# Which rows of an expert's down weights a partition holds: rows 4p to 4p+3 instead of rows p, 128+p, 256+p and 384+p

## What was changed

The view of `w_e2` now splits each 512-row block as (p u k): partition p owns rows 4p to 4p+3; the first down slot of a block takes rows 4p and 4p+1, the second rows 4p+2 and 4p+3. Two rows of a partition that lie in one slot are now next to each other in memory. To match, transpose b of a block reads columns b, b+4, b+8, ... of `gate` instead of columns 128b to 128b+127. Sizes, counts, waits and the order of the work stay.

```diff
-        e2 = t["w_e2"].rearrange("a e (u k p) n -> (a e u) p k n", k=2, p=P)
+        e2 = t["w_e2"].rearrange("a e (c p u k) n -> (a e c) u p k n", u=2, k=2, p=P)
...
-                            load(M0 + 8 + u, e2[2 * EXP_CH * e + 2 * (j - 1) + u], slot2, more=q + 6 * (j - 1))
+                            load(M0 + 8 + u, e2[EXP_CH * e + (j - 1), u], slot2, more=q + 6 * (j - 1))
...
-                        load(M0 + 6 * EXP_CH - 2 + u, e2[2 * EXP_CH * e + 2 * (EXP_CH - 1) + u], slot2, more=q)
+                        load(M0 + 6 * EXP_CH - 2 + u, e2[EXP_CH * e + (EXP_CH - 1), u], slot2, more=q)
...
             def turn_e(want):
                 pe.wait_ge(e_gated, want)
                 for b in range(4):
-                    ins = pe.transpose(ps[:, 4, b * P:(b + 1) * P], gate[:, 0, b * P:(b + 1) * P], ident[:, :])
+                    ins = pe.transpose(ps[:, 4, b * P:(b + 1) * P], gate[:, 0, bass.ds(b, P, 4)], ident[:, :])
                 ins.then_inc(e_turned, 1)
```

## What the kernel has to compute

```python
D_MODEL, SEQ, N_EXPERTS, TOP_K, D_EXPERT = 1024, 256, 8, 2, 3584

def moe_swiglu(h, w_router, w1, w3, w2):
    ...
    for e in range(N_EXPERTS):
        y = y + combine[:, e:e + 1] * ((jax.nn.silu(xt @ w1[e]) * (xt @ w3[e])) @ w2[e])
    return y.reshape(B, S, D)
```

## The kernel as it stood

| What | Value |
|---|---|
| Time, median of 3 runs (lowest to highest) | 1779.52 us (1777.41 to 1780.32) |
| Span of the profiled execution | 1776.3 us |
| TensorE matmuls busy | 1727.1 us (97%) |
| VectorE busy | 1301.4 us (73%) |
| ScalarE busy | 1086.4 us (61%) |
| Share of TensorE in the chain that ended last | 93% |
| Packets of the main DMA queue | 202816, 456.69 MB |
| Loads of expert weights | 336 of 1024 KB, 6.8 us from issue to landing |

### One profiled run, no edit

One profiled execution on the slowest core, in us unless ns is written; L12 is line 12 of the kernel. 1 busy time (PEld: TensorE's weight loads), 2 busy tenths in 40 slices (PEclk: granted clock), 3 DMA queues, 4 the chain that ended last, 5 costly groups with the idle time before them and its releaser, 6 DMA issues.

```text
span 1776.3 us, 22459 instructions
## 1 busy us (share of the span) xinstructions
PE 1727.1 (97%) x8010; PEld 1398.2 (79%) x8010; DVE 1301.4 (73%) x1309; ACT 1086.4 (61%) x1039; POOL 5.1 (0%) x17
## 2 busy tenths in 40 slices
PE   7999999999999999899999999999999999999997
PEld 5877877888787787688788788788788788788785
DVE  6565655545656665588888888888888888888886
ACT  5356545334435654477677677677676777677674
POOL 0000000000000000000000000000000000000000
PEclk9999999999999999899999999999999999999999
DMA  9622435555553242399999899899899899999993
GB/s 304 228 96 71 166 106 179 190 184 171 194 198 105 72 166 95 125 332 362 338 337 368 309 369 362 307 356 374 310 357 361 313 361 339 333 361 341 341 360 125
DMA packets 204030, 460.45 MB, mean 259 GB/s; under 512 B 10512, under 2 KB 13264, under 8 KB 203984
## 3 DMA queue, kind: packets, MB, share of 16 engines
q1 hardware_dynamic: 202816, 456.69, 72.4%
q0 software_dynamic: 592, 2.10, 0.4%
q10 hardware_dynamic: 576, 1.05, 0.2%
HBM read 458.76 MB, written 1.05 MB: 259 GB/s over the span
## 4 chain that ended last, share of the span: by engine, by line
PE 93%; DVE 2%; ACT 2%; SPq 1%; issue 1%; DMA 0%; DVEq 0%; ACTq 0%
PE ps L1169 27%; PE ps L1171 27%; PE ps L1170 27%; PE ps L1496 2%; PE ps L1487 2%; PE ps L1520 1%; PE ps L1199 1%; PE ps L1401 1%; PE ps L1300 1%; PE ps L1379 1%; PE ps L1299 1%; PE ps L1310 0%; DVE w_lo L671 0%; ACT w_hi L394 0%; DMA kv<-mem 0%
## 5 line engine op out<-in xcount | busy, mean ns | idle before, releaser
L671 DVE TENSOR_TENSOR w_lo<-raw,w_hi 128x2048 fp32r<-128x2048 f32 x433 | 989.7, 2291 | 264.8 <-ACT w_hi L394 262.7
L394 ACT ACTIVATE w_hi<-raw 128x2048 fp32r<-128x2048 f32 x433 | 829.8, 1917 | 297.3 <-PE ps L1171 292.9
L1169 PE MATMUL ps<-w_hi,xe_hi 128*128 128x512 f32 x896 | 358.5, 400 | 1.4 <-DVE xe_lo L1070 1.4
L1171 PE MATMUL ps<-w_hi,xe_lo 128*128 128x512 f32 x896 | 354.1, 395 | 0.0
L1170 PE MATMUL ps<-w_lo,xe_hi 128*128 128x512 f32 x896 | 354.1, 395 | 0.0
L1169 PE MATMUL ps<-w_hi,x_hi 128*128 128x512 f32 (+1 forms) x704 | 275.3, 391 | 3.5 <-DVE w_lo L671 2.8
L1170 PE MATMUL ps<-w_lo,x_hi 128*128 128x512 f32 (+1 forms) x704 | 272.0, 386 | 0.0
L1171 PE MATMUL ps<-w_hi,x_lo 128*128 128x512 f32 (+1 forms) x704 | 271.8, 386 | 0.0
L1169 PE MATMUL ps<-w_hi,g_hi 128*128 128x512 f32 x536 | 212.8, 397 | 3.1 <-DVE g_lo L1111 1.7
L1170 PE MATMUL ps<-w_lo,g_hi 128*128 128x512 f32 x536 | 211.9, 395 | 0.0
L1171 PE MATMUL ps<-w_hi,g_lo 128*128 128x512 f32 x536 | 211.9, 395 | 0.0
(11 more groups left out here) (243 smaller groups left out, 1101.7 us busy)
## 6 DMA issues: line engine op xcount, KB each, us to landing
raw<-w_e SPq DMA_DIRECT2D x336, 1024.0 KB, 6.8
raw<-w_ff SPq DMA_DIRECT2D x33, 1024.0 KB, 5.0
raw<-w_in SPq DMA_DIRECT2D x24, 1024.0 KB, 5.4
raw<-w_mkv SPq DMA_DIRECT2D x16, 1024.0 KB, 5.0
raw<-w_out SPq DMA_DIRECT2D x8, 1024.0 KB, 5.0
raw<-w_mq SPq DMA_DIRECT2D x8, 1024.0 KB, 5.0
raw<-w_mo SPq DMA_DIRECT2D x8, 1024.0 KB, 6.1
h<-x SPq DMA_DIRECT2D x1, 1024.0 KB, 5.1
```

The lines of the kernel that those rows point to most:

```text
L394: act.activation(w_hi[:, n % SPLIT, :], raw[:, n % RAW, :], ACT.Copy).then_inc(hi_split, 1)
L671: dve.tensor_tensor(w_lo[:, n % SPLIT, :], raw[:, n % RAW, :], w_hi[:, n % SPLIT, :].bitcast(F32), ALU.subtract).then_inc(lo_split, 1)
L1169: pe.matmul(o, xh, wh, start=first, stop=False, **kw)
L1171: return pe.matmul(o, xl, wh, start=False, stop=last, **kw)
```

## Forecast, written ahead of the run

The prediction took TensorE to bound the kernel in the expert stage. With 0 us from the larger down loads and 0 us from the strided transposes, the time stayed at 1780 us, range 1776 to 1794 us.

## On the chip

Change in run time: +0.14%.

| | before | changed |
|---|---|---|
| Median of 15 runs | 1779.52 us | 1781.67 us |
| Lowest to highest | 1777.14 to 1782.21 us | 1780.04 to 1784.87 us |
| Span of the profiled execution | 1776.3 us | 1778.5 us |

The ratio is 1.0014, with a 95% interval of 1.0008 to 1.0021: the change costs 1.4 to 3.7 us, about 2.5 us. It is a real loss, and most of the interval lies within the bound of 0.2%.

The account below looks back on a forecast made before the run.

Parts of the forecast that it names:

- the bound of 0.2%: Whole kernel: the limit for an unchanged time; chances 0.07 faster beyond it, 0.52 within it, 0.41 slower beyond it.
- TensorE bounds the expert stage, not the DMA: Expert stage: TensorE busy 984.68 of 985.00 us; the DMA share of 0.94 was said not to be a second limit.
- Larger pieces of the down loads: Down loads, one 8 KB piece for two of 4 KB: 0 us expected, at most 0.32 us of TensorE idle back.
- the likeliest case: Transposes of `gate`: a strided weight read runs at the rate of a dense one, adding 0 us; time stays 1780 us.
- The way to the slower side: Weight loads of 224 transposes: half-rate strided read adds 0.055 us each, 12 us, giving 1792 us; odds close to even.
- a quarter of the penalty: Half-rate strided read of the transposes: a quarter of its 12 us was said to pass 0.2% already.
- The prediction's equal split of 0.11 us into a load and a stream: One transpose on TensorE: its 0.11 us taken as a load and a 128-column stream of about 0.055 us apiece.
- The later copies of the transposed values: Copies after the transposes: said to have the next block's up products to hide behind; no separate size given.

## Afterwards

### Why the prediction was right in its time and wrong in a step

The main cause of the outcome is TensorE's read of `gate` at a step. A transpose that reads every fourth column takes 0.119 us of TensorE's time instead of 0.109 us, and 224 of them stand in the chain that sets the end: 224 x 0.010 = 2.2 us, against 2.2 us between the traces from the first transpose to the last and 2.15 us between the medians (1779.52 and 1781.67 us; by the interval of their ratio, 1.4 to 3.7 us). With the strided transposes alone the kernel took 1781.31 us against 1779.68 us, with the new loads alone 1779.65 us.

That the time stayed within 0.2% is in part luck. The forecast had a free read for 0 us or one at half rate for 12 us, and the measured 2.2 us is neither; it is small enough to pass for the first.

- **TensorE bounds the expert stage, not the DMA: right.** Of the 985.00 us of the stage TensorE was busy for 984.68 before and 985.00 after, at a granted clock of 1.00. From 800 to 1700 us the idle time of ScalarE ahead of its copies of the weights was put down to TensorE alone (115.8 us before, 115.0 after; the prediction took the 115.8 for that of the whole stage).
- **Larger pieces of the down loads (8 KB instead of two of 4 KB) are worth 0 us: right.** 14336 fewer packets left the DMA share of the stage at 0.94, and the kernel with the new loads alone was at 0.9998 of the time before (0.9989 to 1.0007). This fits the prediction's reading that a slot is refilled as it comes free and a load that lands sooner only waits longer for its turn; that wait itself was not measured.
- **In the likeliest case a strided read runs at the rate of a dense one, and the sum is 0: wrong, this is the step that failed.** The weight load grew from 140 to 208 ns, and each transpose paid 0.010 us for it. The sum of 1780 us was 1.67 us short; this term was what it lacked, less the 0.48 us by which 1779.52 us had been rounded up.
- **The way to the slower side, a strided read at half rate for 0.055 us a transpose and 12 us in all: the mechanism was right and the size was off.** The read is slower, but the load grew by half and did not double, and it cost 0.010 us a transpose, a fifth of that term. That a quarter of the penalty would already pass the bound of 0.2% was a slip: a quarter of 12 us is 3 us, and the bound is 3.6 us. A load of 208 ns is not a price of 208 ns: the loads of the transposes overlap. Issued 0.109 us apart, dense loads of 0.140 us overlap by 0.03 us; strided ones of 0.208 us issued 0.119 us apart overlap by 0.09 us. Of the 0.068 us by which a load grew, 0.058 us ran beside its neighbours. The prediction's equal split of 0.11 us into a load and a stream had no row under it. The Trainium skill's page TensorE: Matmul & The Clock Gate, section "LDWEIGHTS (loading the stationary operand)", puts a load at its number of columns over 1.2, which is 107 ns for 128 columns, an estimate. That is near the whole 0.109 us of a dense transpose, though the record of a dense load has 140 ns; the 0.119 us of a strided one shows that here the step of the read counts besides the columns.
- **The later copies of the transposed values hide behind the next block's up products: right.** ScalarE's wait for the transposes from 800 to 1700 us grew from 55.4 to 57.0 us, and TensorE had no new wait.

What stays open is what makes a load longer by half while the pace of the transposes drops by a tenth. Only steps of one, two and four values were measured, and only as weights; a strided stream was not tried.

### What to carry to other kernels

Price a slower instruction by the distance between the starts of its like in the chain, not by its own duration: here the duration grew by 68 ns and the pace by 10 ns. Here coarser transfers paid nothing, as the engine that first splits what lands was waiting for TensorE and not for loads; then even a price of 0.010 us, put 224 times on TensorE's path, decides the sign. To see differences of 0.1%, measure from the first to the last row of the stage that the change touches: it separated 2.2 us cleanly where two whole spans differed by 1.6 us by what lay ahead of that stage.

### What the runs showed of the hardware

A float32 weight load of 128 x 128 from SBUF took 140 ns dense, 206 ns at a step of 8 bytes and 208 ns at a step of 16 bytes: the penalty was there in full at the smaller step already. Back to back, transposes with such loads ran 0.109 us apart dense and 0.119 us apart strided. Halving the number of pieces of the down loads, from 4 KB to 8 KB each, changed neither the queue's share (72.3% after; 72.4% and 72.2% in two kernels with the old loads) nor the time by anything that could be measured.
